# The gate/up matrix of an expert as one transfer of 4 MB, in a decoder trunk on one core

## The chip, the core and the metric

The kernel runs on one core of a Trainium2 chip. The time is the device time of one execution in microseconds (us), from three runs. A profile of one further execution gives the rows that are read below. PE is the matrix engine (TensorE; PEld its weight loads), DVE, ACT and POOL are VectorE, ScalarE and GpSimd, and SP is the engine that only issues DMA transfers here. 16 DMA engines carry them.

## The reference

Two layers over 256 tokens of width 1024: an HGRN2 mixer and a differential attention, each followed by a mixture of 32 experts, all in float32. What matters here is the mixture:

```python
def hier_moe(h, wg, bg, we, be, w_gu, w_down):
    ...
    gates = jnp.sum(jax.nn.one_hot(eid, N_EXPERTS, dtype=jnp.float32) * w[..., None], axis=1)

    def expert(acc, inp):
        wgu, wd, g = inp
        a, u = jnp.split(t @ wgu, 2, axis=-1)
        y = (jax.nn.silu(a) * u) @ wd
        return acc + g[:, None].astype(y.dtype) * y, None
```

`wgu` is 1024 x 1024 (4 MB) and `wd` 512 x 1024 (2 MB), so a layer reads 192 MB of expert weights, and both layers 384 MB of the 444 MB that the program moves.

## The kernel before

**Stages.** The program runs the mixer, the expert stage of layer 0, the attention with its projections, the expert stage of layer 1, and a last norm. Every expert runs for up to 32 tokens that are gathered for it; further rounds exist for an expert with more tokens and don't run on these inputs.

**The ring.** Weights pass through `ring`, nine slots of 2 MB (128 partitions x 16 KB). An expert takes three slots in a row: `unit_slot(l, j, i)` with i = 0 and 1 for the two halves of the gate/up matrix and i = 2 for the down matrix, so three experts (j = 0, 1, 2) fill the ring. `gu_v` cuts the gate/up matrix into halves of 512 rows; in each half a partition takes four rows in a row, 16 KB. Each slot has its semaphore `landed[s]`, and a wait asks for 16 times the number of transfers that the slot has had (`BASE`, `used`, `unit_count`).

**SP's order.** `expert_layer` on SP (line 411) issues the nine units of the first three experts, some of them behind waits for the stage before (`first_waits`: in layer 0 unit 5 waits for ot_psum and unit 7 for mix_psum, in layer 1 unit 5 for ox_psum, unit 6 for att_psum, unit 7 for mix_psum). Then a loop issues the other 29 experts in order. The three units of an expert wait for the three signals with which PE frees the slots of the expert three before: `up_half`, `up_done` and `down_done`. SP handles its queue in order.

**PE's order.** For each expert PE gathers its tokens (`gather`, L785), turns them (`turn_rows`, L792), and multiplies with the gate/up matrix (`up`, L803): 64 matmuls, 32 with each half, and each half behind the landing of its own slot. After the first 32 `up` signals up_half, after the other 32 up_done. The gate of an expert is turned (`turn`, L813), the down matrix applied (`down`, L821) and the result added to the tokens (`combine`, L833). In `step` the order is turn and gather, down of expert e, up of expert e + 1, turned rows, combine of e. In the first stage of a layer the first expert's gather comes alone, then its first half of up, then the gather of the second (`begin(0, 0, 0, lambda: fetch(1, 1))`), then its second half.

**The normed rows.** `XN` holds the tokens with the features in the order that fits the partition's rows: `scale` (L1123 on ACT) reads `H` with a step and writes `XN`, and `ffn_gain` holds the gain in the same order.

Of the kernel before, what the change touches and what calls it, by code (L numbers as in the profile page):

```python
# [14 lines left out]
P = 128  # L15
S, D = 256, 1024
TB = S // P
KC = D // P
# [12 lines left out]
NS = 9  # L31
# [22 lines left out]
def trunk(nc, x, a_norm_g, a_w_in, a_lb, a_onorm_g, a_w_out, kv_norm_g, w_kv, b_norm_g, b_w_q, b_lam,  # L54
# [3 lines left out]
    with ctx:  # L58
        def sb(name, shape, dt=F32):
            return ctx.enter_context(nc.sbuf_tensor(name, shape, dt))  # L60

        def sem(name):
            return ctx.enter_context(nc.semaphore(name))
# [9 lines left out]
        ring = sb("ring", [P, NS, 4096])  # L73
        H = sb("H", [P, TB, D])
        XN, XN_r = overlaid("XN", [P, TB, D])
# [13 lines left out]
        ffn_gain = sb("ffn_gain", [P, 2, KC])  # L89
# [88 lines left out]
        landed = [sem(f"landed{i}") for i in range(NS)]  # L178
        x_landed = [sem(f"x_landed{b}") for b in range(TB)]
        small_landed = sem("small_landed")  # L180
        lam_landed = sem("lam_landed")
# [79 lines left out]
        more_landed = [sem(f"more{l}_landed") for l in range(2)]  # L261
# [5 lines left out]
        used = [0] * NS  # L267
# [7 lines left out]
        w_kvv = w_kv.rearrange("(k p) n -> p k n", p=P)  # L275
        w_qv = b_w_q[0].rearrange("(k p) n -> p k n", p=P)
        w_out_b = b_w_out[0].rearrange("(k p) n -> p k n", p=P)
        gu_v = [expert_w_gu[l].rearrange("e (i p k) n -> p e i (k n)", i=2, p=P) for l in range(2)]
        dn_v = [expert_w_down[l].rearrange("e (p c) n -> p e (c n)", p=P) for l in range(2)]

        def unit_source(l, e, i):
            return gu_v[l][:, bass.ds(e, 1), i, :] if i < 2 else dn_v[l][:, bass.ds(e, 1), :]

        def cols(s):
            return ring[:, s, :].rearrange("p (k n) -> p k n", k=KC)
# [9 lines left out]
        ROT = [0, 0]  # L295
        BASE[0] = list(used)
        for u in range(3 * NE):
            used[(u + ROT[0]) % NS] += 1
        B_UNITS = {}
        for name, s in (("k0", 6), ("q0", 7), ("k1", 8), ("q1", 0), ("v0", 1), ("v1", 2), ("o0", 7), ("o1", 8)):  # L300
            B_UNITS[name] = place(s)
# [44 lines left out]
        def unit_count(layer, e, i, third):  # L346
            return (third + BASE[layer][unit_slot(layer, e, i)] + 1) * 16
# [27 lines left out]
        def _(sp):  # L375
# [17 lines left out]
                sp.dma_start(rb[:, l, E8:LG], router_e_b[l].partition_broadcast(P)).then_inc(lam_landed, 16)  # L393
            sp.dma_start(lam, b_lam[0].partition_broadcast(P)).then_inc(lam_landed, 16)
            for l in range(2):
                sp.dma_start(ffn_gain[:, l, :].rearrange("p (i k) -> p i k", i=2),
                             ffn_norm_g[l].rearrange("(i p k) -> p i k", i=2, p=P)).then_inc(lam_landed, 16)
            sp.wait_ge(qf_psum, 1)
            unit(A_UNITS, "g0", cols, w_in[:, :, 6 * 512:7 * 512])
            sp.wait_ge(v_psum, 2)  # L400
# [5 lines left out]

            def expert_unit(l, e, j, i):
                s = unit_slot(l, j, i)
                sp.dma_start(ring[:, s, :].rearrange("p (e n) -> p e n", e=1), unit_source(l, e, i)).then_inc(landed[s], 16)

            def expert_layer(l, first_waits):
                es, xs, ss = main_s[l], more_s[l], stage_s[l]
                for u in range(9):
                    for s_, v_ in first_waits.get(u, ()):
                        sp.wait_ge(s_, v_)
                    expert_unit(l, u // 3, u // 3, u % 3)
                freed = (ss.up_half, ss.up_done, ss.down_done)
                sp.wait_ge(slots_ready, l + 1)
                most = sp.value_load(busiest_i[0:1, 0:1], min_val=0, max_val=S)
                with sp.Fori(0, NE // 3 - 1) as g:  # L420
                    for j in range(3):
                        for i in range(3):
                            sp.wait_ge(freed[i], g * 3 + (j + 1))
                            expert_unit(l, g * 3 + (3 + j), j, i)
                for e in range(NE - NE % 3, NE):
                    for i in range(3):
                        sp.wait_ge(freed[i], e - 2)
                        expert_unit(l, e, e % 3, i)
                if l == 1:
                    sp.wait_ge(ss.up_half, NE - 2)  # L430
                    sp.dma_start(GROW, final_norm_g.partition_broadcast(P)).then_inc(final_gain_landed, 16)

                with sp.If(most > CAP):
                    sp.wait_ge(es.combined, NE)
                    with sp.Fori(0, (ROUNDS - 1)) as r:
                        with sp.Fori(0, NE) as e:
                            for i in range(3):
                                sp.wait_ge(xs.combined, r * NE + e + 1)
                                sp.dma_start(ring[:, i, :].rearrange("p (e n) -> p e n", e=1),
                                             unit_source(l, e, i)).then_inc(more_landed[l], 16)  # L440
                    sp.wait_ge(xs.combined, (ROUNDS - 1) * NE + 1)


# [126 lines left out]
        def _(pe):  # L570
# [269 lines left out]
            def expert_layer(l):  # L840
                es, xs, ss = main_s[l], more_s[l], stage_s[l]
# [22 lines left out]
                def begin(j, e, third, between=None):  # L864
                    s0, s1 = unit_slot(l, j, 0), unit_slot(l, j, 1)
                    up(ss, XE[j], rows(s0), rows(s1), (landed[s0], unit_count(l, j, 0, third)),
                       (landed[s1], unit_count(l, j, 1, third)), e + 1, between)

                def step(j, e, third, last=False, next2=True):
                    turn(es, ss, GD[:, j], e + 1)  # L870
# [23 lines left out]
                with pe.If(most > CAP):  # L894
                    pe.wait_ge(es.combined, NE)
                    pe.sem_inc(xs.combined, 1)
                    with pe.Fori(0, ROUNDS - 1) as r:
                        with pe.Fori(0, NE) as e:
                            n = r * NE + e
                            landed_all = (more_landed[l], n * 48 + 48)  # L900
                            pe.wait_ge(xs.dispatch_built, n + 1)
                            gather(ss, PD[:, 0], NE + n)
                            turn_rows(ss, NE + n + 1)
                            up(ss, XE[0], rows(0), rows(1), landed_all, landed_all, NE + n + 1)
                            turn(xs, ss, GD[:, 0], n + 1)
                            down(ss, rows(2), landed_all, NE + n + 1)
                            combine(xs, ss, NE + n + 1)
                    pe.wait_ge(xs.combined, (ROUNDS - 1) * NE + 1)

            expert_layer(0)  # L910


# [160 lines left out]
        def _(act):  # L1073
            own = Chain(act, act_own)
            af = nc.scalar.activation
# [37 lines left out]
            def router_norm(l):  # L1113

                def square(t):
                    for nh in range(2):
                        act.wait_ge(mixed, 4 * l + 2 * t + nh + 1)
                        c = slice(nh * 512, (nh + 1) * 512)
                        af(SQUARED[t][:, nh], H[:, t, c], ACT.Square, accum_out=half_sums[:, t, nh:nh + 1]).then_inc(half_squares, 1)

                def scale(t):
                    act.wait_ge(block_rstd, TB * l + t + 1)
                    af(XN[:, t, :].rearrange("c (i k p) -> c i k p", i=2, k=4), H[:, t, :].rearrange("c (i p k) -> c i k p", i=2, k=4),  # L1123
                       ACT.Identity, scale=rstd[:, t:t + 1]).then_inc(rows_scaled, 1)

                square(0)
                scale(0)
                square(1)
                scale(1)
# [81 lines left out]
            for t in range(TB):  # L1211
                for nh in range(2):
                    act.wait_ge(o_psum, 4 * t + 2 * nh + 2)
                    for hh in range(4):
                        i = 8 * t + 4 * nh + hh
# [578 lines left out]
```

## Time and profile before

| what | us |
|---|---|
| median of three runs (1204.62 to 1206.99) | 1206.86 |
| profiled execution | 1206.31 |
| its span, first to last instruction | 1204.5 |
| PE busy in it | 913.6 |
| DVE, ACT, POOL busy | 295.5, 221.6, 79.3 |
| bytes moved | 444.15 MB, mean 369 GB/s |

The expert stage of layer 0 runs from about 185 to 627 us and that of layer 1 from about 756 to 1197. In the 40 slices of the page the traffic is 427 to 431 GB/s in all slices that lie inside these stretches, 408 in one, and 97 to 358 in the others. Busy shares over the whole span mix the stages, so each of them is read by itself.

### The profile page before, as it was taken

The numbers are of one execution on the slowest core, as the hardware profiler recorded it, in microseconds if no ns is written. First come the engines' busy times: TensorE is split into PE (matmuls) and PEld (weight loads), VectorE is DVE, ScalarE is ACT, GpSimd is POOL, SyncE is SP. The second block draws the span as 40 slices with busy tenths as digits, with TensorE's granted clock in tenths as the row PEclk, the third lists the DMA queues.
The fourth block names the chain that finished last, engine by engine and source line by source line (L and its number), as shares of the span: only waits on it lengthen the run. The fifth ranks groups of instructions, "written<-read, shape, count | busy, mean of one in ns | idle before, by whom it ended". The sixth has DMA issues, their size and how long they took to land.

```text
span 1204.5 us, 23545 instructions
## 1 busy us (share of the span) xinstructions
PE 913.6 (76%) x10257; PEld 545.6 (45%) x10257; DVE 295.5 (25%) x661; ACT 221.6 (18%) x462; POOL 79.3 (7%) x138
## 2 busy tenths in 40 slices
PE   6999998976667666676669999896676766666674
PEld 6978654433333333333339977443333333333332
DVE  3586522211111111111127874311111111111111
ACT  3564122100000000000017653110000000000001
POOL 1020200000000000000010011000000000000000
PEclk9999698978997989889889999998889998989988
DMA  9624648999999999999998438899999999999996
GB/s 343 198 97 182 280 174 343 427 428 427 430 428 428 428 427 431 428 428 427 428 408 309 174 141 329 358 429 428 429 428 429 428 430 429 427 429 429 428 427 280
DMA packets 50623, 444.15 MB, mean 369 GB/s; under 512 B 8795, under 2 KB 8981, under 8 KB 26005
## 3 DMA queue, kind: packets, MB, share of 16 engines
q1 hardware_dynamic: 50580, 443.54, 88.7%
q8 instruction: 33, 0.54, 0.2%
q14 instruction: 10, 0.07, 0.0%
HBM read 442.48 MB, written 1.05 MB: 368 GB/s over the span
## 4 chain that ended last, share of the span: by engine, by line
DMA 61%; PE 33%; DVE 3%; ACT 1%; issue 1%; POOL 0%; SPq 0%; POOLq 0%; DVEq 0%; ACTq 0%
DMA ring<-in_expert_w_gu_dram 61%; PE PS L645 13%; PE PS L803 7%; PE PS L587 2%; PE PS L821 1%; PE PS L833 1%; PE PS L678 1%; PE PS L785 1%; PE PS L736 1%; PE PS L601 1%; PE PS L745 1%; DVE ring L367 0%; DVE ring_rounded L1423 0%; PE PS L792 0%; PE PS L717 0%
## 5 line engine op out<-in xcount | busy, mean ns | idle before, releaser
L803 PE MATMUL PS<-ring,WK 128*32 128x256 f32 x4096 | 304.8, 450 | 248.6 <-DMA ring<-in_expert_w_gu_dram 247.4
L803 PEld LDWEIGHTS PS<-ring,WK 128*32 128x32 f32 x4096 | 144.6, 126 | 396.3 <-DMA ring<-in_expert_w_gu_dram 228.3
L1592 DVE TENSOR_TENSOR WK<-WK,PS 128x128 f32<-128x128 f32 x64 | 18.4, 287 | 704.3 <-ACT WK L1238 704.3
L821 PE MATMUL PS<-ring,WK 128*32 128x256 f32 x2048 | 122.5, 380 | 1.6 <-DMA ring<-in_expert_w_down_dram 1.6
L1238 ACT ACTIVATE WK<-PS 128x128 f32<-128x128 f32 x64 | 17.7, 277 | 516.6 <-PE PS L803 516.5
L833 PE MATMUL PS<-XT,WK 32*128 32x256 f32 x1024 | 96.1, 446 | 6.7 <-ACT XT L1242 1.0
L501 POOL TENSOR_TENSOR WK<-WK 128x256 f32<-128x256 f32 x64 | 39.2, 615 | 789.0 <-DVE WK L1585 768.5
L821 PEld LDWEIGHTS PS<-ring,WK 128*32 128x32 f32 x2048 | 64.6, 110 | 47.8 <-DMA ring<-in_expert_w_down_dram 7.1
L785 PE MATMUL PS<-XN,WK 128*32 128x256 f32 x1024 | 70.2, 393 | 1.7 <-issue 1.7
L1423 DVE TENSOR_TENSOR ring_rounded<-ring,ring_rounded 128x2048 fp32r<-128x2048 f32 x26 | 60.4, 2334 | 39.1 <-ACT ring_rounded L1138 39.0
L645 PE MATMUL PS<-WK_rounded,ring_rounded 128*128 128x256 f32 x288 | 68.6, 284 | 0.0
L833 PEld LDWEIGHTS PS<-XT,WK 32*128 32x128 f32 x1024 | 42.6, 196 | 49.1 <-PE PS L833 33.2
L645 PE MATMUL PS<-ring_rounded,XT_rounded 128*128 128x512 f32 x192 | 62.2, 396 | 2.8 <-DVE ring_rounded L1423 2.7
L1234 ACT COPY WK<-PS 128x256 f32<-128x256 f32 x64 | 23.8, 372 | 197.2 <-PE PS L785 197.2
L645 PE MATMUL PS<-XT_rounded,ring_rounded 128*128 128x256 f32 x320 | 58.6, 286 | 0.4 <-DVE WK_rounded L1401 0.4
L1138 ACT CAST ring_rounded<-ring 128x2048 fp32r<-128x2048 f32 x26 | 49.7, 1922 | 36.3 <-PE PS L645 33.1
L645 PEld LDWEIGHTS PS<-XT_rounded,ring_rounded 128*128 128x128 f32 x320 | 50.4, 194 | 1.2 <-issue 1.1
L645 PEld LDWEIGHTS PS<-WK_rounded,ring_rounded 128*128 128x128 f32 x288 | 50.8, 193 | 0.0
L645 PE MATMUL PS<-ring_rounded,WK_rounded 128*128 128x512 f32 x128 | 50.0, 391 | 0.0
L1242 ACT COPY XT<-PS 128x256 f32<-128x256 f32 x64 | 23.8, 372 | 98.7 <-PE PS L821 98.7
L645 PEld LDWEIGHTS PS<-ring_rounded,XT_rounded 128*128 128x128 f32 x192 | 36.1, 188 | 11.7 <-DVE ring_rounded L1423 3.6
L1599 DVE COPY WK<-PS 128x256 f32<-128x256 f32 x64 | 27.2, 424 | 51.7 <-PE PS L813 51.7
(228 smaller groups left out, 800.8 us busy)
## 6 DMA issues: line engine op xcount, KB each, us to landing
ring<-in_expert_w_gu_dram SPq DMA_DIRECT2D x128, 2048.0 KB, 40.8
ring<-in_expert_w_down_dram SPq DMA_DIRECT2D x64, 2048.0 KB, 40.3
ring<-in_a_w_in_dram SPq DMA_DIRECT2D x8, 2048.0 KB, 15.1
ring<-in_w_kv_dram SPq DMA_DIRECT2D x4, 2048.0 KB, 21.9
ring<-in_a_w_out_dram SPq DMA_DIRECT2D x2, 2048.0 KB, 7.9
ring<-in_b_w_q_dram SPq DMA_DIRECT2D x2, 2048.0 KB, 32.1
ring<-in_b_w_out_dram SPq DMA_DIRECT2D x2, 2048.0 KB, 7.9
H<-in_x_dram SPq DMA_DIRECT2D x2, 512.0 KB, 4.0
```

The source lines that it names most:

```text
L501: gp.tensor_tensor(GD[:, buf].rearrange("p t (q c) -> p t q c", q=LANES), PD[:, buf].unsqueeze(2).to_broadcast([P, TB, LANES, CAP]), gate[ ...
L587: op = mm(PS[:, bank, :], src[:, k, t * P:(t + 1) * P], w(k), start=(k == 0), stop=(k == KC - 1))
L645: op = mm(out, lhs[a], rhs[b], start=first and i == 0, stop=final and i == 2)
L785: last = mm(PS[CAP * q:CAP * (q + 1), B_XG, 0:YL], pd[:, t], XN[:, t, q * YL:(q + 1) * YL], start=(t == 0), stop=(t == TB - 1), tile_posit ...
L803: last = mm(PS[CAP * q:CAP * (q + 1), B_GU, 0:2 * FL].rearrange("p (a f) -> p a f", a=2), xe[:, k % 2, k // 2, :], cw[:, :, q, :], start=( ...
L821: last = mm(PS[CAP * q:CAP * (q + 1), B_Y, 0:YL], HG[:, c * CAP:(c + 1) * CAP], w[:, c, q * YL:(q + 1) * YL], start=(c == 0), stop=(c == L ...
L833: last = mm(PS[:, 2 * t + q // 2, (q % 2) * YL:(q % 2 + 1) * YL], GT[CAP * q:CAP * (q + 1), t * P:(t + 1) * P], YS[CAP * q:CAP * (q + 1), ...
L1138: nc.scalar.copy(high_of(n), half_of(ring, n)).then_inc(w_high, 1)
L1234: nc.scalar.copy(LR, PS[:, B_XG, 0:YL]).then_inc(ss.rows_taken, 1)
L1242: nc.scalar.copy(YS, PS[:, B_Y, 0:YL]).then_inc(ss.y_taken, 1)
L1423: vt(half_of(ring_r, n), half_of(ring, n), high_of(n).bitcast(F32), ALU.subtract).then_inc(w_low, 1)
L1599: nc.vector.tensor_copy(GT, PS[:, B_TR, 0:2 * P]).then_inc(ss.turned_taken, 1)
```

## The change

The gate/up matrix of an expert is one transfer of 4 MB. Partition p takes rows 8p to 8p + 7, which is one run of 32 KB in memory, and the run fills two slots side by side. The order of the features in `XN` and `ffn_gain` follows. The transfer counts on the first slot's semaphore; both halves of `up` wait for it. In its loop SP issues it after up_done of the expert three before, since both slots must be free; up_half is still signalled. Units 0, 3 and 6 of the first three experts keep their waits but issue nothing: the transfer goes out in the place of units 1, 4 and 7, behind the waits of both.

```diff
-        gu_v = [expert_w_gu[l].rearrange("e (i p k) n -> p e i (k n)", i=2, p=P) for l in range(2)]
+        gu_v = [expert_w_gu[l].rearrange("e (p k) n -> p e (k n)", p=P) for l in range(2)]
...
         def unit_source(l, e, i):
-            return gu_v[l][:, bass.ds(e, 1), i, :] if i < 2 else dn_v[l][:, bass.ds(e, 1), :]
+            return (dn_v if i else gu_v)[l][:, bass.ds(e, 1), :]
+
+        def unit_place(s, i):
+            v = ring[:, s, :] if i else ring[:, s:s + 2, :].rearrange("p s n -> p (s n)")
+            return v.rearrange("p (e n) -> p e n", e=1)
...
         for u in range(3 * NE):
-            used[(u + ROT[0]) % NS] += 1
+            if u % 3 != 1:
+                used[(u + ROT[0]) % NS] += 1
...
-                sp.dma_start(ffn_gain[:, l, :].rearrange("p (i k) -> p i k", i=2),
-                             ffn_norm_g[l].rearrange("(i p k) -> p i k", i=2, p=P)).then_inc(lam_landed, 16)
+                sp.dma_start(ffn_gain[:, l, :], ffn_norm_g[l].rearrange("(p k) -> p k", p=P)).then_inc(lam_landed, 16)
...
-                sp.dma_start(ring[:, s, :].rearrange("p (e n) -> p e n", e=1), unit_source(l, e, i)).then_inc(landed[s], 16)
+                sp.dma_start(unit_place(s, i), unit_source(l, e, i)).then_inc(landed[s], 16)
...
-                    expert_unit(l, u // 3, u // 3, u % 3)
-                freed = (ss.up_half, ss.up_done, ss.down_done)
+                    if u % 3:
+                        expert_unit(l, u // 3, u // 3, 0 if u % 3 == 1 else 2)
+                freed = {0: ss.up_done, 2: ss.down_done}
...
                     for j in range(3):
-                        for i in range(3):
+                        for i in (0, 2):
                             sp.wait_ge(freed[i], g * 3 + (j + 1))
                             expert_unit(l, g * 3 + (3 + j), j, i)
...
                     up(ss, XE[j], rows(s0), rows(s1), (landed[s0], unit_count(l, j, 0, third)),
-                       (landed[s1], unit_count(l, j, 1, third)), e + 1, between)
+                       (landed[s0], unit_count(l, j, 0, third)), e + 1, between)
...
-                    af(XN[:, t, :].rearrange("c (i k p) -> c i k p", i=2, k=4), H[:, t, :].rearrange("c (i p k) -> c i k p", i=2, k=4),
+                    af(XN[:, t, :].rearrange("c (k p) -> c k p", k=KC), H[:, t, :].rearrange("c (p k) -> c k p", k=KC),
```

Three places show it in the programs' order of instructions; lines move by up to five numbers (L409 becomes L413). On SP, the loads ahead of the expert stage of layer 0, before:

```order
L409 DMA ring<-in_expert_w_gu_dram 128x4096 [waits g_psum]
L409 DMA ring<-in_expert_w_gu_dram 128x4096
L409 DMA ring<-in_expert_w_down_dram 128x4096
L409 DMA ring<-in_expert_w_gu_dram 128x4096 x2
L409 DMA ring<-in_expert_w_down_dram 128x4096 [waits ot_psum]
L409 DMA ring<-in_expert_w_gu_dram 128x4096
L409 DMA ring<-in_expert_w_gu_dram 128x4096 [waits mix_psum]
L409 DMA ring<-in_expert_w_down_dram 128x4096
```

and after:

```order
L413 DMA ring<-in_expert_w_gu_dram 128x8192 [waits g_psum]
L413 DMA ring<-in_expert_w_down_dram 128x4096
L413 DMA ring<-in_expert_w_gu_dram 128x8192
L413 DMA ring<-in_expert_w_down_dram 128x4096 [waits ot_psum]
L413 DMA ring<-in_expert_w_gu_dram 128x8192 [waits mix_psum]
L413 DMA ring<-in_expert_w_down_dram 128x4096
```

All of the third expert's gate/up matrix now stands behind the wait for mix_psum, where its first half stood ahead of it. On SP, the refill of one expert in the loop of layer 0 (ISA is the wait), with the loop's counter behind it, before:

```order
L409 ISA [waits stage0_up_half]
L409 DMA ring<-in_expert_w_gu_dram 128x4096
L409 ISA [waits stage0_up_done]
L409 DMA ring<-in_expert_w_gu_dram 128x4096
L409 ISA [waits stage0_down_done]
L409 DMA ring<-in_expert_w_down_dram 128x4096
```

and after:

```order
L413 ISA [waits stage0_up_done]
L413 DMA ring<-in_expert_w_gu_dram 128x8192
L413 ISA [waits stage0_down_done]
L413 DMA ring<-in_expert_w_down_dram 128x4096
L428 REGISTER_ALU
```

The wait for up_half is gone, and the first bytes of an expert go out behind up_done. On PE, inside the loop, the down product of one expert and the up product of the next, whose matrix lies in slots 6 and 7, before:

```order
L821 MATMUL PS<-ring,WK 32x256 [waits stage0_act_done,landed5]
L821 MATMUL PS<-ring,WK 32x256 x15
L803 MATMUL PS<-ring,WK 32x256 [waits landed6,stage0_gather_taken]
L803 MATMUL PS<-ring,WK 32x256 x15
L803 MATMUL PS<-ring,WK 32x256 [waits landed7]
L803 MATMUL PS<-ring,WK 32x256 x15
```

and after:

```order
L825 MATMUL PS<-ring,WK 32x256 [waits stage0_act_done,landed5]
L825 MATMUL PS<-ring,WK 32x256 x15
L807 MATMUL PS<-ring,WK 32x256 [waits landed6,stage0_gather_taken]
L807 MATMUL PS<-ring,WK 32x256 x15
L807 MATMUL PS<-ring,WK 32x256 [waits landed6]
L807 MATMUL PS<-ring,WK 32x256 x15
```

Nothing moves on PE; the first half waits for the landing of the whole matrix. (A matmul of the program's order is two on the chip.)

## Rows read from the trace of the kernel before

**Rows 1.** The page: the span, and busy time of each engine.

```profile
span 1204.5 us, 23545 instructions
PE 913.6 (76%) x10257; PEld 545.6 (45%) x10257; DVE 295.5 (25%) x661; ACT 221.6 (18%) x462; POOL 79.3 (7%) x138
```

**Rows 2.** The page: chain that ended last, by engine; gate/up issues, us to landing.

```profile
DMA 61%; PE 33%; DVE 3%; ACT 1%; issue 1%; POOL 0%; SPq 0%; POOLq 0%; DVEq 0%; ACTq 0%
...
ring<-in_expert_w_gu_dram SPq DMA_DIRECT2D x128, 2048.0 KB, 40.8
```

**Rows 3.** Busy time by windows: the stream of layer 0, and landing to down.

```profile
core 0: us, PE busy (x) PEld busy (x) DVE busy (x) ACT busy (x) POOL busy (x), PEclk, DMA share, GB/s
230.00:617.00 387.00, 263.30 (x3492) 128.13 (x3484) 40.31 (x130) 26.92 (x79) 15.37 (x25) 0.89 1.01 428
1187.29:1192.58 5.29, 5.16 (x54) 2.36 (x58) 0.69 (x2) 0.28 (x1) 0.00 (x0) 0.68 0.82 341
```

**Rows 4.** DMA traffic from 1000 to 1044.05 us, three experts of layer 1.

```profile
DMA packets 1296, 18.87 MB, mean 428 GB/s; under 512 B 144, under 2 KB 144, under 8 KB 144
```

**Rows 5.** Timeline of PE in mid-stream: start, us, engine, line, operation [idle before].

```profile
304.36 1.93 PE L803 MATMUL PS<-ring,WK 128*32 128x256 f32 x32 [1.64 <-DMA ring<-in_expert_w_gu_dram]
309.17 1.93 PE L803 MATMUL PS<-ring,WK 128*32 128x256 f32 x32 [2.87 <-DMA ring<-in_expert_w_gu_dram]
...
338.53 3.50 PE L803 MATMUL PS<-ring,WK 128*32 128x256 f32 x32 [2.96 <-DMA ring<-in_expert_w_gu_dram]
```

**Rows 6.** DMA traffic from 640 to 650 us, projection weights in runs of 2 KB.

```profile
DMA packets 1905, 3.85 MB, mean 385 GB/s; under 512 B 30, under 2 KB 30, under 8 KB 1904
```

**Rows 7.** Timeline of SP's issues at the start of both expert stages.

```profile
176.90 0.44 SPq L409 DMA_DIRECT2D ring<-in_expert_w_down_dram  x1
192.31 2.92 SPq L409 DMA_DIRECT2D ring<-in_expert_w_gu_dram  x2
...
762.24 2.89 SPq L409 DMA_DIRECT2D ring<-in_expert_w_gu_dram  x2
```

**Rows 8.** Chain in order of time, stage starts: start us, us, what.

```profile
188.80 3.28 PE PS L803 x32
192.08 0.86 PE PS L785 x16
192.94 1.73 PE PS L803 x32
...
207.21 3.45 PE PS L803 x64
...
758.60 3.39 PE PS L803 x32
```

**Rows 9.** DMA traffic in 40 slices from 176 to 193 us.

```profile
DMA  0009917699999989999999998998300000000000
```

**Rows 10.** Chain in order of time, last expert of both layers.

```profile
617.52 2.99 PE PS L803 x32
...
1187.33 2.78 PE PS L803 x32
1190.11 1.21 PE PS L833 x8
...
1191.36 0.84 PE PS L833 x8
1192.21 0.37 PE PS L813 x2
1192.58 1.91 PE PS L821 x32
```

**Rows 11.** Timeline of ACT ahead of the first expert of layer 0.

```profile
179.20 2.16 ACT L1123 ACTIVATE XN<-H,rstd 128x1024 f32<-128x1024 f32 x1 [1.22 <-POOL rstd L491]
...
184.05 0.21 ACT L1228 ACTIVATE WK<-WK 128x8 f32<-128x8 f32 x1 [1.39 <-DVE WK L1576]
```

More of the change, by code:

```diff
@@ L425, in expert_layer @@
                 for e in range(NE - NE % 3, NE):
-                    for i in range(3):
+                    for i in (0, 2):
                         sp.wait_ge(freed[i], e - 2)
@@ L436, in expert_layer @@
                         with sp.Fori(0, NE) as e:
-                            for i in range(3):
+                            for i in (0, 2):
                                 sp.wait_ge(xs.combined, r * NE + e + 1)
-                                sp.dma_start(ring[:, i, :].rearrange("p (e n) -> p e n", e=1),
-                                             unit_source(l, e, i)).then_inc(more_landed[l], 16)
+                                sp.dma_start(unit_place(i, i), unit_source(l, e, i)).then_inc(more_landed[l], 16)
                     sp.wait_ge(xs.combined, (ROUNDS - 1) * NE + 1)
@@ L899, in expert_layer @@
                             n = r * NE + e
-                            landed_all = (more_landed[l], n * 48 + 48)
+                            landed_all = (more_landed[l], n * 32 + 32)
                             pe.wait_ge(xs.dispatch_built, n + 1)
```

## Prediction

> **What bounds the kernel now.** I read the shares of the page first, then the chain that ended last, then the expert stretches by windows and by DMA traffic, and last the timelines of the places where the DMA queue restarts and where a stretch ends. The reader is to see that TensorE is busy 76% of the span [rows 1] while the chain is 61% DMA on the gate/up matrix [rows 2]. From 230 to 617 us the 16 DMA engines are 1.01 busy at 428 GB/s, and PE works 263.30 of 387.00 us [rows 3]. A stretch of 44.05 us moves 18.87 MB, three experts, in 1152 packets of 16 KB and 144 small ones [rows 4]: one expert takes 14.68 us of DMA, and of these PE needs 263.30/387 x 14.68 = 10.0. PE waits for gate/up ahead of both halves of the up product (1.64, 2.87, 2.96 us) [rows 5]. So an expert stage lasts from the moment the queue restarts, through all that is still to load, to the last landing, and then a short tail of PE work. The change touches each of the three.
>
> **1. The rate.** Per expert and DMA engine there are 3 x 8 data packets and 3 small ones, 27 (the 1296 by 48); afterwards 8 of 32 KB, 8 of 16 KB and 2 small ones, 18. The price of a packet comes from two stretches in which the engines never rest. The first: 44.05 x 16 = 704.8 us of engine time for 1296 packets and 18.87 MB [rows 4]. The second, loads in runs of 2 KB: 10 x 16 = 160 us for 1905 packets and 3.85 MB [rows 6]. Solving 1296a + 18.87b = 704.8 and 1905a + 3.85b = 160 gives b = 36.7 us per MB and a = 9.9 ns per packet. Nine packets fewer save 89 ns, so an expert's period falls from 14.68 to 14.59 us (428 to 431 GB/s). Of each layer's 32 experts three are loaded ahead of the stage and 29 in it: 2 x 29 x 0.089 = 5.2 us. **Gain 5.2 us.** Bounds: 0.6 us if a run of 32 KB travels as two packets and only the small one goes (9.9 ns x 58), and 58 x 27 x 9.9 ns = 15.5 us if every fixed cost vanished. I take 5.2: the packets that go are of the kind whose price the two rows give.
>
> The transfers at 428 GB/s have 16 KB from one partition's run to the next, and no row of this kernel has 32 KB. The Trainium skill, page "DMA: Bandwidth & Descriptors", section "Latency and other measured facts", says that row pitches at large powers of two slow HBM, 207 GB/s at 512 KiB; were 32 KB already of that kind, the stage would take up to twice as long. No run here shows it.
>
> **2. The start of a stage.** The ring's nine slots hold three experts. It is full before the first expert runs, so the queue rests until a slot is free. Before, slot 0 is refilled on up_half, after 32 matmuls, at 192.31, and slot 1 on up_done, 2.92 - 0.33 = 2.59 us later, at 194.90; in layer 1 the pair starts at 762.24 with 2.56 us between [rows 7]. Now nothing is issued before up_done. What lies between the two signals is PE's work and stays: 0.86 us of gather and 1.73 of up [rows 8]. PE doesn't feel it at once, with the next experts in the ring, but once it has caught up with the stream it follows it to the end, so a late start arrives there whole. **Loss 2.6 + 2.6 = 5.2 us.** The third expert's first half, formerly issued ahead of mix_psum, moves behind it: its 2 MB are 4.9 us more to carry after the down matrix's issue at 176.90. That traffic ends near 189 before [rows 9] and near 194 now, still ahead of 194.9, and PE wants this expert at 207.21 [rows 8]: nothing, at most 0.5 us. Behind SP's new wait stand the down matrix and the next experts; in mid-stream a transfer lands 40.8 us after its issue [rows 2], almost three experts, so a refill that is a few microseconds later there leaves the queue full and costs nothing.
>
> **3. The tail.** The last gate/up byte lands as far from the stream's start as before. Then, half the up product is already done: there follow 2.78 us of up, 1.21 + 0.84 of combine and 0.37 of turn, and down starts at 1192.58, 5.25 us after [rows 10]; layer 0 has 2.99 for the same half. The down matrix lands 4.9 us after gate/up, so it was just not the bound. Now all 64 matmuls follow the landing. Half of them take 3.28 to 3.39 us at the lower clock and 1.73 at the full one [rows 8]. Full clock throughout: 3.5 + 1.4 + 0.4 = 5.3 us, no loss. First half low: 3.4 + 1.7 + 1.4 + 0.4 = 6.9, loss 1.7. Both halves low and some of the rest: 6.8 + 1.8 = 8.6, loss 3.3. Before, PE had rested 2.9 us ahead of this half, and the granted clock from landing to down was 0.68 [rows 3]; now its two rests become one of nearly 5 us (14.6 - 10.0), so I count on the low level for more than the first half: 2.2 per layer. What follows the tail of layer 0 is bound by PE, DVE and ScalarE, so it counts there too. **Loss 4.4 us**, between 0 and 6.6.
>
> **4. At nothing.** In mid-stream PE's work per expert is the same, and stays inside 14.6 us even if the lower clock adds 2.5 to its 10.0. The scaling of XN reads H in steps of 8 elements, not 4: it takes 2.16 us now, and ScalarE is idle 1.39 us ahead of its next dependent step [rows 11], which hides up to 1.4 of a longer one; what is over delays the router's exponent and not the dispatch that PE waits for. SP issues 64 transfers fewer, on a queue that mostly waits.
>
> **Sum:** -5.2 + 5.2 + 4.4 = +4.4 us. Against the profiled run of 1206.31 us (span 1204.5) that is 1210.7; that run lies 0.55 below the median of 1206.86, and from the median it is **1211.3 us**, 0.36% slower. Less than 0.2% (2.4 us) can't be told from no change here.
>
> **Rivals.**
> - *The clock is kind to the tails*, with at most 1 us lost in each: +0 to +2, 1206.9 to 1209. For it: the length of a low stretch varies, 1.93 and 3.50 us for the same half [rows 5]. Against: the longer rest. 0.24.
> - *Not slower: long runs flow more freely than the fixed cost says.* Place: the 58 streamed experts. To make good 9.6 us it must win 166 ns in each, so a packet of 32 KB must take under 1202 ns where 9.9 + 32.8 x 36.7 gives 1212: its fixed cost must vanish. With every fixed cost gone, +9.6 - 15.5 = -5.9: 1201. 0.08.
> - *The change doesn't do what it says:* a run of 32 KB travels as two packets, +9.6 - 0.6 = +9.0: 1215.9. Nothing in the rows excludes it. 0.10.
> - *The wider pitch slows the stream:* each per cent costs 58 x 0.147 = 8.5 us, so 1220 at one per cent. It decides from 0.6%, where it eats the gain. The page named under 1 stands behind this one. 0.05.
> - *PE becomes the bound at the lower clock:* 10 us would grow towards 20, more than 14.6, and 58 experts could lose up to 5 us each. It needs the low level for over 9 of 14.6 us; against it, full-speed halves follow on rests in the rows [rows 5]. 0.02.
>
> **How the numbers follow.** The forecast case (tails 2.6 to 6.6, the rest as summed) goes from +2.6 to +6.6, 1209.5 to 1213.5, and holds 0.51. The range takes in the kind clock, the split packets and the nearer part of the freer flow: 1205.5 to 1217. Slower: 0.51 + 0.10 + 0.05 + 0.02 = 0.68. Same: 0.24 and 0.01 of the freer flow. Faster: 0.07.
>
> **What would show it.** Right: 864 data and small packets where 1296 stood in three experts, at 431 GB/s; an expert's period of 14.59 us; the first refill 2.6 us after the first half of the first up product; one wait of 4 to 5 us per expert where there were two; the last down 7 to 7.5 us after the landing; a granted clock below 0.89 in the stretch. Wrong: 428 GB/s or less (step 1), a refill on time (step 2), a tail of 5.3 us or above 9 (step 3), PE without a wait on DMA in mid-stream (step 4).

## The result, and the profile after

The changed kernel takes 1211.99 us (median of 20 runs, 1206.08 to 1216.87) against 1206.92 us before (20 runs, 1203.4 to 1211.82). The ratio is 1.0041, with a 95% interval of 1.0028 to 1.0055: about 5 us slower, where 4.4 were forecast. The profiled execution took 1213.4 us.

The page of the kernel after, with its span, its chain by engine, and the issues of the expert weights (KB each, median us to landing):

```profile
span 1211.6 us, 23375 instructions
...
DMA 57%; PE 37%; DVE 3%; ACT 1%; issue 1%; POOL 0%; SPq 0%; POOLq 0%; DVEq 0%; ACTq 0%
...
ring<-in_expert_w_gu_dram SPq DMA_DIRECT2D x64, 4096.0 KB, 38.1
ring<-in_expert_w_down_dram SPq DMA_DIRECT2D x64, 2048.0 KB, 38.1
```

The gate/up matrix goes in 64 transfers instead of 128, and the chain's share on PE is four points larger than in [rows 2]. The traffic of three experts in mid-stream, from 1000 to 1043.83 us:

```profile
DMA packets 864, 18.87 MB, mean 431 GB/s; under 512 B 96, under 2 KB 96, under 8 KB 96
```

Against [rows 4] these are the same bytes in 864 packets instead of 1296, at 431 GB/s instead of 428. (The views count MB as 10^6 bytes, so a transfer of 4 MB is 4.19 MB there.) So a run of 32 KB is one packet, and the stream is faster. Averaged over 240 to 590 and 820 to 1140 us, from each transfer's last packets to those three experts later, three experts take 43.83 us where they took 44.05; the times of three experts below are measured in the same way. Busy time by windows after: the same stretch as in [rows 3], and the way from the last landing to the start of down in both layers.

```profile
230.00:617.00 387.00, 271.87 (x3478) 141.88 (x3474) 41.33 (x133) 26.93 (x79) 15.98 (x26) 0.85 1.00 430
619.55:626.75 7.20, 7.07 (x86) 4.19 (x90) 0.70 (x2) 0.28 (x1) 0.00 (x0) 0.76 0.99 387
1192.56:1199.77 7.21, 7.08 (x86) 4.20 (x90) 0.69 (x2) 0.28 (x1) 0.00 (x0) 0.76 0.57 236
```

PE's granted clock in the stretch fell from 0.89 to 0.85 of full speed, and the way from landing to down grew from 5.29 to 7.21 us, although its mean clock is higher (0.76 against 0.68): more work stands in it. The timeline of PE in mid-stream shows one wait per expert, where [rows 5] has two:

```profile
312.77 5.35 PE L807 MATMUL PS<-ring,WK 128*32 128x256 f32 x64 [4.43 <-DMA ring<-in_expert_w_gu_dram]
```

The start of both stages, from the chain in order of time; it answers to [rows 8]:

```profile
190.15 3.58 PE PS L807 x32
193.72 0.86 PE PS L789 x16
194.59 1.73 PE PS L807 x32
...
762.83 3.64 PE PS L807 x32
766.47 1.17 PE PS L789 x16
767.65 1.73 PE PS L807 x32
```

and SP's first refills behind it, in the timeline, as in [rows 7]:

```profile
196.54 0.36 SPq L413 DMA_DIRECT2D ring<-in_expert_w_gu_dram  x1
...
769.62 0.35 SPq L413 DMA_DIRECT2D ring<-in_expert_w_gu_dram  x1
```

The refill now stands behind the second half of up, 6.39 and 6.79 us after the first matmul, where it stood 3.51 and 3.64 us after it. The DMA traffic in 40 slices from 176 to 199 us (0.575 us each) shows that the later load of the third expert is out of the way by then:

```profile
DMA  0000009950919393939969692999999992000983
```

Its traffic ends about 195 us, and the refill is issued at 196.54. The end of layer 1 in the chain, against [rows 10]:

```profile
1192.60 5.35 PE PS L807 x64
1197.95 0.69 PE PS L837 x8
...
1198.68 0.71 PE PS L837 x8
1199.40 0.37 PE PS L817 x2
1199.77 1.91 PE PS L825 x32
```

All of up follows the landing and takes 5.35 us, combine 1.4 and turn 0.37.

Each expert stage can now be cut into the three parts of the prediction, by the starts of instructions in the timelines: from the first matmul of up to the first refill, from there to the last gate/up landing (the start of the piece of up that waits for it), and from there to the first matmul of down. Numbers are us, layer 0 / layer 1; e1 to e11 are the experiments below (e7 and e9, which add work ahead of the tail, have their numbers in the text).

| kernel | first up to refill | refill to last landing | landing to down | ratio to before (95% interval) |
|---|---|---|---|---|
| before | 3.51 / 3.64 | 425.21 / 425.09 | 5.26 / 5.18 | 1 |
| after | 6.39 / 6.79 | 423.05 / 422.98 | 7.09 / 7.09 | 1.0041 (1.0028 to 1.0055) |
| e1 order of rows alone | 3.85 / 3.88 | 424.78 / 424.85 | 4.92 / 4.89 | 1.0001 (0.998 to 1.0021) |
| e2 4 MB in runs of 16 KB | 6.31 / 7.21 | 424.96 / 424.91 | 8.06 / 6.83 | 1.0106 (1.0081 to 1.013) |
| e3 first refill and last expert split | 3.40 / 3.71 | 424.61 / 422.91 | 4.92 / 5.32 | 0.9972 (0.9955 to 0.9989) |
| e4 before, late start | 6.32 / 6.27 | 424.96 / 425.07 | 4.96 / 4.90 | 1.0045 (1.0026 to 1.0064) |
| e5 first refill split | 3.55 / 3.70 | 425.06 / 424.68 | 7.89 / 6.85 | 1.0013 (0.9998 to 1.0029) |
| e6 last expert split | 6.43 / 6.34 | 422.77 / 423.02 | 5.18 / 5.32 | 1.0015 (0.9999 to 1.003) |
| e8 before, late tail | 3.44 / 3.88 | 424.98 / 425.03 | 7.50 / 7.91 | 1.0051 (1.003 to 1.0071) |
| e10 before, runs of 8 KB | 3.67 / 3.31 | 429.55 / 429.43 | 5.33 / 5.18 | 1.006 (1.0036 to 1.0085) |
| e11 as e3, third expert split too | 3.57 / 3.22 | 422.78 / 422.66 | 5.33 / 5.29 | 0.9957 (0.9944 to 0.997) |

For the profiled pair the change is: starts +2.88 and +3.15, streams -2.16 and -2.11, tails +1.83 and +1.91, together +5.5. The two spans differ by 7.1; the remaining 1.6 lie outside these three parts (the first matmul of up in layer 0 came 1.35 us later, the attention stage took 0.33 longer, the last norm 0.08 less). The 1.35 us look like no effect of the change: e6, which runs the same code up to there, has its first matmul of up in layer 0 at 187.00 us, where the kernel before has it at 188.80.

### The profile page after: what moved, and what is told of

Same layout as the page of the kernel before. It is cut to its first block, busy times and chain, and to the rows that moved or that the text cites. A ratio compares the mean times of both kernels' runs of the same rounds, so it can differ in the third digit from the quotient of the medians.

```text
span 1211.6 us, 23375 instructions
## 1 busy us (share of the span) xinstructions
PE 937.6 (77%) x10257; PEld 576.6 (48%) x10257; DVE 295.5 (24%) x661; ACT 221.6 (18%) x462; POOL 79.2 (7%) x138
## 4 chain that ended last, share of the span: by engine, by line
DMA 57%; PE 37%; DVE 3%; ACT 1%; issue 1%; POOL 0%; SPq 0%; POOLq 0%; DVEq 0%; ACTq 0%
DMA ring<-in_expert_w_gu_dram 57%; PE PS L649 13%; PE PS L807 11%; PE PS L591 2%; PE PS L825 1%; PE PS L682 1%; PE PS L837 1%; PE PS L789 1%; PE PS L740 1%; PE PS L605 1%; PE PS L749 1%; DVE ring L372 0%; DVE ring_rounded L1427 0%; PE PS L796 0%; DMA H<-in_x_dram 0%
## 5 line engine op out<-in xcount | busy, mean ns | idle before, releaser
L807 PE MATMUL PS<-ring,WK 128*32 128x256 f32 x4096 | 336.6, 500 | 232.9 <-DMA ring<-in_expert_w_gu_dram 231.7
L807 PEld LDWEIGHTS PS<-ring,WK 128*32 128x32 f32 x4096 | 176.1, 142 | 390.5 <-issue 245.7
L825 PE MATMUL PS<-ring,WK 128*32 128x256 f32 x2048 | 122.4, 379 | 0.0
L837 PE MATMUL PS<-XT,WK 32*128 32x256 f32 x1024 | 91.4, 426 | 6.6 <-ACT XT L1246 1.0
L825 PEld LDWEIGHTS PS<-ring,WK 128*32 128x32 f32 x2048 | 66.5, 110 | 43.6 <-issue 0.7
L837 PEld LDWEIGHTS PS<-XT,WK 32*128 32x128 f32 x1024 | 40.0, 182 | 44.2 <-PE PS L837 31.4
L789 PEld LDWEIGHTS PS<-XN,WK 128*32 128x32 f32 x1024 | 27.5, 110 | 23.9 <-issue 13.2
```

Of the source, the lines that this page charges most:

```text
L789: last = mm(PS[CAP * q:CAP * (q + 1), B_XG, 0:YL], pd[:, t], XN[:, t, q * YL:(q + 1) * YL], start=(t == 0), stop=(t == TB - 1), tile_posit ...
L807: last = mm(PS[CAP * q:CAP * (q + 1), B_GU, 0:2 * FL].rearrange("p (a f) -> p a f", a=2), xe[:, k % 2, k // 2, :], cw[:, :, q, :], start=( ...
L825: last = mm(PS[CAP * q:CAP * (q + 1), B_Y, 0:YL], HG[:, c * CAP:(c + 1) * CAP], w[:, c, q * YL:(q + 1) * YL], start=(c == 0), stop=(c == L ...
L837: last = mm(PS[:, 2 * t + q // 2, (q % 2) * YL:(q % 2 + 1) * YL], GT[CAP * q:CAP * (q + 1), t * P:(t + 1) * P], YS[CAP * q:CAP * (q + 1), ...
```

## The experiments

**e1, the order of rows alone.** The kernel before, with gate/up still in two halves.

```diff
-        gu_v = [expert_w_gu[l].rearrange("e (i p k) n -> p e i (k n)", i=2, p=P) for l in range(2)]
+        gu_v = [expert_w_gu[l].rearrange("e (p i k) n -> p e i (k n)", i=2, p=P) for l in range(2)]
```

and the lines of `ffn_gain` and `XN` as in the change.

> The kernel before, with the new order of rows alone: gate/up still goes in two transfers of 2 MB, but a partition's two runs of 16 KB lie side by side in memory, so the runs of one transfer are 32 KB apart, and the scaling of XN reads H in steps of 8. Theory (the order of rows costs nothing, the gain of the change comes from longer packets): period of three experts 44.05 us as before, 428 GB/s, ratio to before 1.000 within 0.002, the scaling on ScalarE still about 2.15 us. Rival 1 (the gain comes from the order of rows in memory): period 43.83 us as after the change, ratio about 0.996. Rival 2 (wider pitch slows the stream, and longer packets hide it): period above 44.1 us, ratio above 1.002.

Measured: 1.0001, and three experts take 44.05 us. The stream by windows, 250 to 600 us, has 429 GB/s in this profile:

```profile
250.00:600.00 350.00, 241.88 (x3168) 117.67 (x3168) 37.32 (x120) 24.51 (x72) 14.75 (x24) 0.89 1.01 429
```

Runs that lie 32 KB apart stream as fast as before, so neither rival holds. The scaling of XN in steps of 8 elements is as long as it was in steps of 4 ([rows 11] has 2.16 us); the view of this line in e1 gives the number of instructions, and minimum, median and maximum in ns:

```profile
L1122 ACT ACTIVATE XN<-H,rstd x4: 2147/2150/2319, 163.3 to 749.5; 128x1024 f32<-128x1024 f32 x4
```

**e2, one transfer of 4 MB in runs of 16 KB.** The kernel after, with the old order of rows.

```diff
-        gu_v = [expert_w_gu[l].rearrange("e (p k) n -> p e (k n)", p=P) for l in range(2)]
+        gu_v = [expert_w_gu[l].rearrange("e (i p k) n -> p e i (k n)", i=2, p=P) for l in range(2)]
...
-            v = ring[:, s, :] if i else ring[:, s:s + 2, :].rearrange("p s n -> p (s n)")
+            return ring[:, s:s + 2, :].rearrange("p (e s) n -> p e s n", e=1)
```

> The kernel after, with the old order of rows: one transfer of 4 MB, one wait, one semaphore, but in two runs of 16 KB per partition. Theory (each packet has a fixed price of 8 to 10 ns): only the small packet goes, three experts take 44.05 - 0.03 = 44.02 us, while the late start (5.2) and the longer tails (3.7) stay: about 8.5 us slower than before, ratio 1.007. Rival (the price belongs to the transfer, and two transfers instead of three save it): three experts take 43.83 us and the ratio is that of the change, 1.004.

Measured: 1.0106, three experts 44.05 us. The DMA traffic from 1000 to 1044.05 us:

```profile
DMA packets 1248, 18.87 MB, mean 428 GB/s; under 512 B 96, under 2 KB 96, under 8 KB 96
```

As many transfers as in the kernel after, and the speed of the kernel before: what gains is the length of the run, not the size of the transfer. Against [rows 4] one small packet per expert and engine is gone (1248 packets, not 1296), and three experts still take as long (the theory had 0.03 us less), so the small packet saves nothing that shows. The loss without the gain is larger than the 8.5 us that I expected: 12.8 by the ratio, at least 9.8 by its interval. The profile's parts add up to 2.8 + 3.6 for the starts and 2.8 + 1.7 for the tails, less 0.4 in the streams, so 10.4 us; its first matmul of up in layer 0 also comes 1.6 us later than before. The clock over these short stretches differs from run to run.

**e3, first refill and last expert split.** The kernel after, but experts 3 and 31 of each layer go in two transfers of 2 MB (`gu_half` is the view of e1).

```diff
+                s = unit_slot(l, 0, 0)
+                gu_halves(l, 3, 0, ((ss.up_half, 1), (ss.up_done, 1)), (s, s))
...
+                        if e == NE - 1 and i == 0:
+                            s = unit_slot(l, e, 0)
+                            gu_halves(l, e, e % 3, ((ss.up_half, e - 2), (ss.up_done, e - 2)), (s, s + 1))
```

> The kernel after, but in each layer the gate/up matrices of expert 3 (the first refill) and of expert 31 (the last) go as two transfers of 2 MB, refilled on up_half and up_done, and the last expert's first half of up waits for its own half alone. Theory (the loss is all in the late start and the tails, the gain all in the packets between): first refill one half of up earlier (about 2.6 us per layer), down of the last expert 5.3 us after the landing, three experts 43.83 us; 4 us faster than before, 9 faster than after: ratio to before 0.9966. Rival 1 (the loss has another place, such as PE's colder clock or the later load of the third expert): stays above 1.000. Rival 2 (starts or tails alone): near 1.000.

Measured: 0.9972, faster than both kernels. The refill is early again and the tails are 4.92 and 5.32 us. In layer 0 the chain before down no longer ends with up but with the down matrix:

```profile
582.65 38.36 DMA ring<-in_expert_w_down_dram
621.00 0.04 issue
621.05 1.98 PE PS L849 x32
```

One number did not fit: in layer 0 the last landing came 424.61 us after the refill and not 423 (in layer 1 it came after 422.91). e5 and e11 take that up.

**e4, the late start alone.** The kernel before with one wait more.

```diff
+                sp.wait_ge(ss.up_done, 1)
                 with sp.Fori(0, NE // 3 - 1) as g:
```

> The kernel before with one wait more: SP waits for up_done of the first expert before it refills the first slot, in both layers; all else as before. Theory (a late start arrives whole at the end): the last gate/up landing of each layer 2.6 us later, +5.2 us in all, ratio 1.0043. Rival (the queue has slack in the first experts, since PE has three of them in the ring, and catches up): landing where it was, ratio 1.000.

Measured: 1.0045, that is 5.4 us (3.1 to 7.7). Both pieces are issued together, 6.32 us after the first matmul of up (185.85 us), and the landing follows 424.96 us later, as before:

```profile
192.17 0.88 SPq L409 DMA_DIRECT2D ring<-in_expert_w_gu_dram  x2
```

So the whole delay arrives at the end: from the first matmul of up to the last landing it is 431.28 and 431.34 us instead of 428.72 and 428.73, 5.2 us in both layers together. The second half's issue 2.6 us behind the first cost the kernel before at most 0.25 us.

**e5, the first refill split, and e6, the last expert split.** Each is one half of e3.

> The kernel after with the first refill of each layer (expert 3) in two transfers of 2 MB on up_half and up_done; the last expert in one. Theory (start and tail add up): the refill comes 3.5 to 3.7 us after the first matmul of up instead of 6.4 to 6.8, the tail stays at 7.1 us; about 6 us faster than after, 1 faster than before, ratio to before 0.999 (0.997 to 1.001). Rival (the start has slack and the gain of splitting both came from the tail): 1.003.

> The kernel after with the last expert of each layer in two transfers of 2 MB, each half of up behind its own; the first refill in one. Theory: from the last landing to down about 5.2 us instead of 7.1, late start unchanged; 3.7 us faster than after, 1.5 slower than before, ratio 1.001 (0.999 to 1.003). Rival (the tail is not what costs): 1.004, as after.

Measured: 1.0013 and 1.0015, 3.4 and 3.1 us faster than the change, and together 6.5 of the 8.3 us that e3 gains on it (1.0041 to 0.9972), which the intervals allow. e6 is as expected: 5.18 and 5.32 us from landing to down. e5 gains about half of the 6 us that I expected. In e5 the refill is 2.8 and 3.1 us earlier than in the kernel after, but the landing follows it 425.06 and 424.68 us later, against 423.0: 1.7 to 2.0 us per layer are given back. The page's DMA view from 176 to 196 us in e5 shows why:

```profile
DMA  0993099190935909369091789999889965597995
```

The traffic of the third expert is still running when the refill is issued at 190.62; there is no idle time left to win. The 2 MB that the change moved behind mix_psum are the cause, by this reading; e11 tests it.

How such an overlap becomes a delay shows in part. The DMA traffic from refill to last landing in layer 1, in the kernel after (769.62 to 1192.60 us), in e5 (763.13 to 1187.81) and in e3 (761.15 to 1184.06):

```profile
DMA packets 8273, 181.42 MB, mean 429 GB/s; under 512 B 912, under 2 KB 912, under 8 KB 912
...
DMA packets 8485, 182.28 MB, mean 429 GB/s; under 512 B 944, under 2 KB 944, under 8 KB 944
...
DMA packets 8583, 181.52 MB, mean 429 GB/s; under 512 B 960, under 2 KB 960, under 8 KB 960
```

e5 carries 0.86 MB more than the kernel after at the same speed, which is 2.0 us. About half of it is the third expert's rest: of its 6.32 MB 5.87 had moved when the refill was issued. The other half belongs to what is queued behind the last gate/up matrix and was moved ahead of its landing: in the 6 us after the landing 1.28 MB are left to move, where the kernel after has 1.69. Why it runs ahead is not shown. Nor does the rest alone set the price: in e3 it is 0.23 MB in layer 0, which loses 1.6 us, and 0.20 MB in layer 1, which loses nothing.

**e7, extra matmuls ahead of the last up product.** The kernel after, with 18 matmuls that keep PE at work; their result is overwritten by up.

```diff
+                    if isinstance(e, int) and e == NE - 2:
+                        for n in range(18):
+                            mm(PS[:, B_GU, 0:2 * FL], ident[:], XN[:, 0, 0:2 * FL], start=True, stop=True)
                     if not last:
```

> The kernel after with 18 matmuls more (identity by 256 columns of XN, into the bank of up before it starts) between the down product of expert 30 and the up product of expert 31, in each layer: they keep PE at work in the idle time ahead of the last landing, and their result is overwritten. Theory A (the tail is longer because the low clock falls into it): granted clock 1.0 over the tail, 64 matmuls of up in 3.5 us instead of 5.4, down 5.3 us after the landing instead of 7.1; 3.6 us faster than after. Theory B (it is longer because all of up follows the landing, whatever the clock): tail stays near 7.1 us.

Measured: 1.0072. I had priced the extra matmuls at half of what they take. PE's timeline at the end of layer 0:

```profile
611.80 8.04 PE L881 MATMUL PS<-XN,ident 128*128 128x256 f32 x36
619.76 3.66 PE L807 MATMUL PS<-ring,WK 128*32 128x256 f32 x64
```

They ran 8 us and held up the last expert, so the whole was slower than the change. Still, up took 3.66 us behind them and not 5.35, and down started 5.41 us after up, in both layers.

**e9, the same with 9 extra matmuls.**

> As the run with 18 extra matmuls, but with 9: one of them takes 0.44 us, not 0.22, so the 18 ran on for 8.04 us, some 4 us past the last landing; 9 take 4.0 us and fit the rest of 4.5 us. Theory A (the clock makes the longer tail): up takes 3.7 us instead of 5.4 and down starts 5.4 us after the landing instead of 7.1, in both layers; 3.4 us faster than after, ratio to before 1.0013. Theory B (the clock doesn't matter to the end): ratio as after, 1.004.

Measured: 1.0007 (0.999 to 1.0023), 3.4 parts in a thousand or 4 us below the change. The profiled execution shows 1.7 of them, in one layer; the others were not profiled. Its two layers ran the same code with two outcomes, in PE's timeline:

```profile
614.71 4.15 PE L881 MATMUL PS<-XN,ident 128*128 128x256 f32 x18
619.13 3.66 PE L807 MATMUL PS<-ring,WK 128*32 128x256 f32 x64 [0.27 <-DMA ring<-in_expert_w_gu_dram]
...
1182.51 4.15 PE L881 MATMUL PS<-XN,ident 128*128 128x256 f32 x18
1189.48 5.35 PE L807 MATMUL PS<-ring,WK 128*32 128x256 f32 x64 [2.81 <-DMA ring<-in_expert_w_gu_dram]
```

In layer 0 PE rested 0.27 us before the landing, up took 3.66 us, and down started 5.41 us after the landing. In layer 1 it rested 2.81 us, up took 5.35 us, and down started 7.09 us after. The granted clock over up, by windows:

```profile
619.13:622.72 3.59, 3.59 (x64) 2.36 (x64) 0.00 (x0) 0.00 (x0) 0.00 (x0) 1.00 0.96 403
1189.48:1194.76 5.28, 5.28 (x65) 3.23 (x65) 0.00 (x0) 0.00 (x0) 0.00 (x0) 0.68 0.77 319
```

So at full clock the change's tail is 5.4 us, about what the prediction worked out (5.3), and 1.7 of its 7.1 us are the lower clock. The old tail had the lower clock too. Where it fell at full clock, as in layer 0 of e1, it took 4.92 us, and its last wait was for the down matrix (1.00 in this row, from landing to down, is the granted clock):

```profile
617.59:622.51 4.92, 3.66 (x51) 1.76 (x51) 1.12 (x3) 0.28 (x1) 0.00 (x0) 1.00 0.98 400
```

At equal, full clock the change's tail is thus 0.5 us longer. The rest of the 1.8 is the clock: it costs 1.7 us on the new tail and 0.3 on the old. The extra matmuls are not the only way to the full clock: in e9 itself the up product of expert 30 in layer 1 took as short a time after a rest of 3.19 us, with no extra work ahead of it:

```profile
1174.87 3.66 PE L807 MATMUL PS<-ring,WK 128*32 128x256 f32 x64 [3.19 <-DMA ring<-in_expert_w_gu_dram]
```

So the length of the rest does not decide by itself. What the runs show is that up ran at full clock in all three tails in which the extra matmuls reached to within 0.3 us of it, and at the lower one, for most or all of it, in all six profiled tails of unsplit last experts without them (after, e2, e5).

**e8, the late tail alone.** The kernel before, with the wait of the change in the last expert only.

```diff
                     s0, s1 = unit_slot(l, j, 0), unit_slot(l, j, 1)
+                    if isinstance(e, int) and e == NE - 1:
+                        pe.wait_ge(landed[s1], unit_count(l, j, 1, third))
```

> The kernel before, but in the last expert of each layer PE waits for both halves of gate/up before the first half of up; transfers and refills as before. Theory (the tail of the change is this wait alone): from the last landing to down 7.1 us instead of 5.2, in both layers, +3.8 us, ratio 1.0032. Rival (the old clock pattern, with rests of 3 us, hides it): below 6 us, ratio under 1.001.

Measured: 1.0051, that is 6.2 us where I had expected 3.8, and 7.50 and 7.91 us from landing to down instead of 7.1. The chain at the end of layer 1:

```profile
1188.83 6.17 PE PS L803 x64
1195.00 0.69 PE PS L833 x8
```

Up took 6.17 us, most of it at the lower clock. The wait alone makes the tail; how long depends on where the low clock lies. PE also rests longer here, 7.86 and 7.38 us ahead of up, where it rests 4.47 and 4.26 in the kernel after.

**e10, runs of 8 KB.** The kernel before with gate/up in two transfers of 2 MB, each with two runs per partition; the order of rows follows.

```diff
-        gu_v = [expert_w_gu[l].rearrange("e (i p k) n -> p e i (k n)", i=2, p=P) for l in range(2)]
+        gu_v = [expert_w_gu[l].rearrange("e (i p k) n -> p e i (k n)", i=4, p=P) for l in range(2)]
```

> The kernel before with gate/up in runs of 8 KB: two transfers of 2 MB as before, each with two runs per partition; rows ordered to match, down as before. 16 packets more per expert and DMA engine. Theory (each packet has a fixed price of 8.1 ns, from 0.073 us for 9 packets in the change): an expert takes 0.13 us longer, three take 44.46 us instead of 44.07, and 58 streamed experts 7.5 us more, ratio 1.0062. Rival (only runs above 16 KB differ, or the price is the transfer's): 44.07 us, ratio 1.000.

Measured: 1.006. The DMA traffic from 1000 to 1044.46 us:

```profile
DMA packets 2059, 18.83 MB, mean 424 GB/s; under 512 B 144, under 2 KB 144, under 8 KB 144
```

Three experts take 44.51 us, 0.46 more, so 16 packets per expert and engine cost 0.15 us, 9.5 ns each. The change's own packets have the same price, if it is put on the eight data packets of an expert alone: 0.225 us over three experts is 9.4 ns for each of 24.

**e11, the third expert split too.** Experts 2, 3 and 31 of each layer go in transfers of 2 MB as in the kernel before, all others in one of 4 MB.

```diff
+                    if u in (6, 7):
+                        s = unit_slot(l, 2, 0)
+                        sp.dma_start(ring[:, s + u - 6, :].rearrange("p (e n) -> p e n", e=1),
+                                     gu_half[l][:, bass.ds(2, 1), u - 6, :]).then_inc(landed[s], 16)
+                    elif u % 3:
```

> The kernel with the first refill and the last expert split, and with the third expert's gate/up split too, so that its first 2 MB go out ahead of the wait for mix_psum as in the kernel before; all other experts in one transfer. Open: with the first refill split, the last landing came 424.9 and 424.7 us after the refill, not 423.0 as in the kernel after, so 1.8 us per layer of the earlier refill were lost. Theory (the third expert's 6 MB, issued at mix_psum, still occupy the queue when the early refill comes): 423.0 us in both layers, first traffic of the refill into an idle queue, ratio to before 0.9955 to 0.997, 1 to 3 us faster than with only first and last split. Rival (the loss comes from the refill's own split or the longer runs): 424.7 us or more in at least one layer, ratio as there, 0.997.

Measured: 0.9957 (0.9944 to 0.997), a median of 1201.76 us, the fastest kernel of this case. By the time alone it can't be told from e3, whose interval reaches down to 0.9955. But the last landing now comes 422.78 and 422.66 us after the refill, as the theory had it, and the rival's 424.7 is in neither layer. The traffic from 176 to 196 us has ended when the refill is issued at 197.09 us (in this profile the loads and the first matmul of up alike come about 5 us later than in the kernel before):

```profile
DMA  0000000000009409999699998999996991000000
```

With the three places undone, what is left of the change is its gain: 2.43 us less in each stream of this profile, 4.9 together, beside 5.2 us by the ratio (3.6 to 6.8). The 27 experts in one transfer account for 2.0 of the 2.43; streams of one kind differ by a few tenths of a us, as e1 against before.

## Why the prediction was right, point by point

The time came near and the mechanism held in all three parts. The sizes of the terms were off, and in step 3 one comparison was.

- **What bounds.** It held: outside e3 and e5, whose refill meets other traffic, the streams of the table differ by the length of the runs and otherwise by at most 0.4 us, and e4 shows that a late restart reaches the end whole.
- **Step 1, the rate.** The mechanism held and its size was a little high. Nine packets fewer were to save 89 ns per expert; three experts went from 44.05 to 43.83 us, so it is 75 ns, and 4.3 us in all instead of 5.2. The price was a little lower, 9.4 to 9.5 ns per data packet (the change, e10) and not 9.9, and the ninth packet, the small one, saved nothing (e2). e2 also shows that the price hangs on the run and not on the transfer. At a pitch of 32 KB nothing slows: e1 streams at 428 to 429 GB/s, and the kernel after at 430 to 431. The Trainium skill's page "DMA: Bandwidth & Descriptors", section "Latency and other measured facts", gives 207 GB/s for copies between tensors in HBM at a row pitch of 512 KiB; no run here has such a pitch.
- **Step 2, the start.** 2.6 us per layer were forecast, and in the profiled pair it is 2.88 and 3.15. The pieces between the two signals are as forecast in layer 0 (0.86 + 1.73); the rest is that the first half of up took 3.58 and 3.64 us instead of 3.28 and 3.39, and in layer 1 the gather 1.17 instead of 0.86, more of it at the lower clock. e4, with the delay alone, puts the term at the forecast 5.2 by its profile (5.4 by its ratio). The third expert's later load cost nothing, as forecast, since the refill is late as well. The late refill covered it: with the refill early again (e3 and e5), this load cost 1.6 to 2.0 us in three of the four stages and nothing in the fourth, and e11, which takes it away, has the full stream back in both. What decides how much it costs stays open.
- **Step 3, the tail.** Forecast 2.2 per layer, measured 1.83 and 1.91 in the pair. The lengths held: 5.41 us at full clock (e7, and layer 0 of e9), and 7.1 with the low clock on the first half of up and part of the rest. What missed is "no loss" at full clock. It set the new tail at full clock against the old one at the lower; the old one at full clock takes 4.92 us (e1), so 0.5 us are lost at any clock. That this term has no fixed size is also plain from e2 and e8, with 6.83 to 8.06.
- **Step 4.** It held: the scaling takes 2.15 us as before, and PE still waits 4.4 us in mid-stream at a clock of 0.85.
- **The sum** was +4.4; the medians differ by 5.1. In the pair the three parts add up to 5.5: 0.9 us of gain too much in the forecast, 0.7 of tail too much, and 0.8 of start too little. So it came near in part because misses on single terms cancelled.
- **The rivals.** Split packets: excluded by the 864 packets. Freer flow: excluded, since the change saves 9.4 ns for each packet that goes and e10 pays 9.5 for each that comes, so a longer run saves its fixed price and no more. Wider pitch: excluded by e1. PE as the bound: excluded by its waits. The kind clock came in none of the six profiled tails without extra matmuls, but e7 and e9 made it happen.

## What to carry to other kernels

A longer run in a stream that DMA bounds is worth its packets and no more: about 9 ns for each data packet spared, here 4.3 us in 1207. A larger transfer costs its granularity at the two ends of the stream, where the first free half can't be refilled yet and the last landed half can't be used yet, so make transfers large in the middle and keep them small for the first refill, for what is loaded ahead of it, and for the last unit; that turned 5 us lost into 5 us won. When a delay is taken away, look for what had hidden behind it.

## What the runs showed of the hardware that I had not expected

- The same code at the same place took 3.66 or 5.35 us for 64 matmuls, at a granted clock of 1.00 or 0.68 (e9, layers 0 and 1), with 0.27 us of rest ahead of it in one and 2.81 in the other; one expert earlier it took 3.66 after 3.19 us of rest.
- Reading with a step of 8 elements is as fast for ScalarE as with a step of 4 (medians of 2150 ns in e1 and 2156 before, for 1024 float32 elements per partition), but a step of 2, which the order of rows in e10 brings, takes little more than half of that:

```profile
L1128 ACT ACTIVATE XN<-H,rstd x4: 1225/1236/1244, 162.9 to 754.5; 128x1024 f32<-128x1024 f32 x4
```

- A float32 matmul of 128 by 128 by 256 counts as two in the trace and took 0.44 to 0.46 us for the pair (e7: 8.04 us for 36; e9: 4.15 for 18); I had counted one of the two.
- The executions of one kernel spread over 8 to 11 us (1203.4 to 1211.8 before, 1206.1 to 1216.9 after) with equal work. In the profiles the parts that differ from one execution to the next are the short PE stretches at the lower clock; that this is all of the spread was not tried.
